# Forming the hidden-activation sums of the FFN down product on GpSimd in place of VectorE

**Trace summary.** One profiled execution on the slowest core, in us unless ns is written; L12 is line 12 of the kernel. 1 busy time (PEld: TensorE's weight loads), 2 busy tenths in 40 slices (PEclk: granted clock), 3 DMA queues, 4 the chain that ended last, 5 costly groups with the idle time before them and its releaser, 6 DMA issues.

```text
span 2438.9 us, 46139 instructions
## 1 busy us (share of the span) xinstructions
PE 2249.0 (92%) x17463; PEld 2183.0 (90%) x17463; DVE 1800.3 (74%) x2859; ACT 991.8 (41%) x1482; POOL 418.4 (17%) x298
## 2 busy tenths in 40 slices
PE   7999998677799988999999999998899999899994
PEld 7999987555699987999999999997899999899994
DVE  5332367676533445988888888889999989989977
ACT  5222242243211333544444444444454544444443
POOL 2434353344244331300000000000000000000000
PEclk9999999899899999999999999998999999999997
DMA  6222343477422232433333333334555555545554
GB/s 239 87 87 86 98 134 118 140 259 261 175 87 86 86 146 97 159 116 131 122 131 124 128 129 121 118 128 150 151 174 155 152 133 159 151 118 156 143 163 132
DMA packets 99887, 337.07 MB, mean 138 GB/s; under 512 B 13521, under 2 KB 29938, under 8 KB 98354
## 3 DMA queue, kind: packets, MB, share of 16 engines
q1 hardware_dynamic: 84528, 279.75, 34.4%
q0 software_dynamic: 11472, 37.40, 7.7%
q10 hardware_dynamic: 3762, 18.21, 2.0%
HBM read 286.07 MB, written 49.23 MB: 137 GB/s over the span
## 4 chain that ended last, share of the span: by engine, by line
PE 54%; issue 26%; POOL 10%; DVE 7%; DMA 2%; ACT 1%; SPq 1%; POOLq 0%; DVEq 0%; ACTq 0%
PE psum L2512 25%; PE psum L2465 25%; POOL hl L560 9%; DMA page_rows<-in_pool_n 1%; DMA page_cols<-in_pool_t 1%; SPq L450 1%; PE psum L2297 1%; PE psum L2020 1%; DVE up_units L1739 0%; PE psum L2194 0%; DVE square L1200 0%; DVE x_out L2007 0%; PE psum L2247 0%; DVE hl_blocks L1748 0%; DVE hidden_sums L1828 0%
## 5 line engine op out<-in xcount | busy, mean ns | idle before, releaser
L2020 PE MATMUL psum<-xg,hl 128*128 128x272 f32 x4128 | 531.6, 291 | 31.5 <-DVE xg L1163 20.3
L2020 PEld LDWEIGHTS psum<-xg,hl 128*128 128x128 f32 x4128 | 527.9, 191 | 34.2 <-POOL hl L560 20.9
L987 ACT CAST hl_blocks<-up_units 128x768 fp32r<-128x768 f32 x248 | 207.3, 836 | 622.7 <-PE psum L2512 344.9
L560 POOL TENSOR_TENSOR hl<-raw,hl 128x1024 fp32r<-128x1024 f32 x128 | 316.5, 2474 | 561.3 <-ACT hl L613 465.8
L1748 DVE TENSOR_TENSOR hl_blocks<-up_units,hl_blocks 128x768 fp32r<-128x768 f32 x248 | 236.6, 954 | 87.4 <-ACT hl_blocks L987 87.3
L2465 PE MATMUL psum<-x_terms,hl_blocks 128*128 128x272 f32 x1890 | 266.8, 288 | 0.0
L592 POOL DMA_DIRECT2D x_keep<-down_out x37 | 31.6, 855 | 1328.3 <-DVE down_out L1941 1328.3
L2465 PEld LDWEIGHTS psum<-x_terms,hl_blocks 128*128 128x128 f32 x1890 | 248.8, 188 | 0.0
L613 ACT CAST hl<-raw 128x1024 fp32r<-128x1024 f32 x100 | 104.5, 1047 | 350.5 <-PE psum L2020 271.2
L2512 PE MATMUL psum<-hidden_terms,hl_blocks 128*128 128x272 f32 x1536 | 220.4, 292 | 28.6 <-issue 14.5
L2512 PEld LDWEIGHTS psum<-hidden_terms,hl_blocks 128*128 128x128 f32 x1536 | 204.7, 191 | 30.8 <-issue 14.8
(11 more groups left out here) (330 smaller groups left out, 3435.5 us busy)
## 6 DMA issues: line engine op xcount, KB each, us to landing
up_units<-in_w_stream SPq DMA_DIRECT2D x248, 512.0 KB, 3.8
raw<-in_w_stream SPq DMA_DIRECT2D x128, 512.0 KB, 3.6
page_cols<-in_pool_t SPq DMA_DIRECT2D x128, 192.0 KB, 5.9
x_keep<-down_out POOLq DMA_DIRECT2D x37, 544.0 KB, 6.4
h_keep<-hidden_out SPq DMA_DIRECT2D x32, 544.0 KB, 3.0
hidden_in<-h_keep SPq DMA_DIRECT2D x32, 544.0 KB, 3.9
page_rows<-in_pool_n POOLq DMA_DIRECT2D x128, 128.0 KB, 4.4
x<-in_x_t ACTq DMA_DIRECT2D x4, 1088.0 KB, 12.3
```

Source lines behind the costliest of these rows:

```text
L560: nc.gpsimd.tensor_tensor(HL[s % 2][:, 1, :, :], RAW[:, s, :, :], HL[s % 2][:, 0, :, :].bitcast(F32), ALU.subtract).then_inc(w_lo, 1)
L987: nc.scalar.copy(HLA[r % 2][:, 0, :, :], UW[:, r % 4, 2:8, :]).then_inc(u_hi, 1)
L2020: last = mm(PSUM[:, s + half, 0:HALF], HL[slot][:, wp, blk, :], src[:, xp, k, HALF * half:HALF * (half + 1)], start=start and n == 0, stop ...
```

**Old kernel.**

| what | value |
|---|---|
| median of 3 runs | 2438.11 us (2438.01 to 2439.27) |
| profiled execution | 2440.78 us, span 2438.9 us |
| TensorE busy | 2249.0 us (92%) |
| VectorE busy | 1800.3 us (74%) |
| ScalarE busy | 991.8 us (41%) |
| GpSimd busy | 418.4 us (17%) |

**Task.**

```python
def layer_tail(x, mix, mk, mv, norm_mem_g, w_mem_q, w_mem_o, norm_ffn_g, w_ffn_up, w_ffn_down):
    x = x + mix
    x = x + memory_attend(rms_norm(x, norm_mem_g), mk, mv, w_mem_q, w_mem_o)
    hf = rms_norm(x, norm_ffn_g)
    return x + jnp.square(jax.nn.relu(hf @ w_ffn_up)) @ w_ffn_down
...
y_prompt = rms_norm(xp, final_norm_g)
y_sample = rms_norm(xs, final_norm_g)
```

**Patch.** The three instructions that form the sums of a hidden pair move, with their waits and signals, from VectorE's program to GpSimd's. GpSimd makes those of pairs 0 to 3 first. Then, in its loop over the rounds, it makes those of pair r + 1 before it waits for round r's output and issues that round's accumulating transfer. VectorE's program loses form_sums and its three calls; the shapes, the buffers and the order of the arithmetic stay.

```diff
--- before.py
+++ after.py
@@ -583,8 +583,36 @@
                 for s in range(4):
                     unit_low(i, s)
 
+            def hidden_differences(p):
+
+                i, src = p % 8, HIN[p % 2]
+                pool.wait_ge(ld_hin[p % 2], UNIT_LOADS + 16 * (p // 2 + 1))
+                pool.wait_ge(w_used, form_after(p))
+                nc.gpsimd.tensor_tensor(HAR[i][:, 1:3, 1, :], src[:, 1:3, :], src[:, 0:1, :].to_broadcast([P, 2, HALF]), ALU.subtract)\
+                    .then_inc(h_step, 1)
+
+            def hidden_fifth(p):
+
+                i = p % 8
+                pool.wait_ge(h_step, 2 * p + 1)
+                nc.gpsimd.tensor_tensor(HAR[i][:, 3, 1, :], HIN[p % 2][:, 2, :], HAR[i][:, 1, 1, :], ALU.add).then_inc(h_step, 1)
+
+            def hidden_second(p):
+
+                i = p % 8
+                pool.wait_ge(h_step, 2 * p + 2)
+                nc.gpsimd.tensor_tensor(HAR[i][:, 0, 1, :], HIN[p % 2][:, 3, :], HAR[i][:, 3, 1, :], ALU.subtract).then_inc(h_sum, 1)
+
+            for p in range(4):
+                hidden_differences(p)
+                hidden_fifth(p)
+                hidden_second(p)
             pool.wait_ge(st_x, 16)
             for r in range(DOWN_ROUNDS):
+                if 4 <= r + 1 < DOWN_PAIRS:
+                    hidden_differences(r + 1)
+                    hidden_fifth(r + 1)
+                    hidden_second(r + 1)
                 if r in DIRECT:
                     continue
                 o = ROUND_OUT[r]
@@ -1794,26 +1822,6 @@
                 for d in range(2):
                     stt(HO[:, d, :], HO[:, d, :], 0.0, RX[:, :], ALU.max, ALU.mult).then_inc(u_relu, 1)
 
-            def hidden_differences(p):
-
-                i, src = p % 8, HIN[p % 2]
-                dve.wait_ge(ld_hin[p % 2], UNIT_LOADS + 16 * (p // 2 + 1))
-                dve.wait_ge(w_used, form_after(p))
-                tt(HAR[i][:, 1:3, 1, :], src[:, 1:3, :], src[:, 0:1, :].to_broadcast([P, 2, HALF]), ALU.subtract)\
-                    .then_inc(h_step, 1)
-
-            def hidden_fifth(p):
-
-                i = p % 8
-                dve.wait_ge(h_step, 2 * p + 1)
-                tt(HAR[i][:, 3, 1, :], HIN[p % 2][:, 2, :], HAR[i][:, 1, 1, :], ALU.add).then_inc(h_step, 1)
-
-            def hidden_second(p):
-
-                i = p % 8
-                dve.wait_ge(h_step, 2 * p + 2)
-                tt(HAR[i][:, 0, 1, :], HIN[p % 2][:, 3, :], HAR[i][:, 3, 1, :], ALU.subtract).then_inc(h_sum, 1)
-
             def hidden_terms_lo(p):
 
                 i = p % 8
@@ -1834,14 +1842,6 @@
                     if FORM_AT[p] + 1 == q:
                         hidden_terms_lo(p)
                         hidden_sums_lo(p)
-
-            def form_sums(q):
-
-                for p in range(DOWN_PAIRS):
-                    if FORM_AT[p] == q:
-                        hidden_differences(p)
-                        hidden_fifth(p)
-                        hidden_second(p)
 
             def up_pair(j, first, final):
 
@@ -1866,7 +1866,6 @@
                     up_sums_lo(j, r)
                     if final:
                         form_lo(r - 5)
-                        form_sums(r - 5)
                 up_first_out(j)
                 up_sums(j, 5)
 
@@ -1968,7 +1967,6 @@
                         down_last_out(r)
                     up_sums(0, n + 2)
                     form_lo(q)
-                    form_sums(q)
                     continue
                 for r in before:
                     up_middle_out(SEVEN + r)
```

**Effect.** Slower: a run takes 0.72% more time than it did.

The changed kernel took 2455.8 us (median of 4 runs, 2451.8 to 2459.32) beside 2438.06 us for the kernel before: a ratio of 1.0072 (95% interval 1.0057 to 1.0088), about 17.7 us slower. The prediction was 2448 us in a range of 2435 to 2464. The profiled execution took 2451.8 us with a span of 2450.2.

The account below looks back on a forecast made before the run. VectorE was taken to bound the start of the down phase and TensorE the rest. About 8 us from eight or nine early pairs plus 2 us from 23 later rounds made 10 us: 2448 us, range 2435 to 2464.

Parts of the forecast that it names:

- The rival: Down phase: GpSimd makes the sums later, delaying ScalarE's casts and the weights; the experiments put it at about 2456 us with late signals.
- VectorE sets the end at the start, TensorE later: Down phase: VectorE is the limit from 1680 to 1800 us; later TensorE is, leaving VectorE some 0.7 us per four-unit round.
- eight or so: Pairs formed up to 1800 us: relieving VectorE of 1.60 us per pair would alone give back about 9 us.
- each holds the other off: VectorE and GpSimd delay each other: a 128x544 VectorE sum of about 0.73 us took 2.80 beside a GpSimd subtraction.
- nearly all: Down phase: nearly all VectorE work can be held off, so it loses up to 2.55 us per pair in place of 1.60.
- The price of a pair: Three GpSimd instructions take about 2.55 us per pair, all lost by VectorE in place of 1.60: net 0.95 us more.
- The early term: Start of the down phase: eight or nine pairs cost about 8 us directly.
- The late term: The 23 later rounds: about 6 us of excess, most of it regained, counted as 2 us.
- most back where TensorE pauses: Later rounds: VectorE regains most of the about 6 us during TensorE's pauses, leaving 2 us.
- The excess of a round: Each of 23 later rounds needs about 0.95 us more where 0.7 is free: 0.25 us over.
- Lateness of the sums: Possible extra, unsized: GpSimd's wait for a gap between VectorE's instructions may delay ScalarE's cast of the sums.

**Why the prediction was right, and where its sum was off.**

**The main cause.** The three sums per hidden pair left VectorE, but each GpSimd instruction that took their place held off a VectorE instruction, and VectorE is the limit in the first part of the down phase and close to it later (busy 96.49 of 100 us before the change). In the timeline of the changed kernel the three GpSimd instructions of a pair (1.36, 0.85 and 0.83 us) lengthened three VectorE instructions by 2.10 us together, where 1.60 us had been taken away. That GpSimd's instructions alone can do it was shown with VectorE's program left as it was and GpSimd instructions of the same sizes added on data that nobody uses: 2482.2 us beside 2436.97. The rival, that GpSimd hands the sums over too late, was met by leaving the sums out altogether: 2431.06 us (beside 2436.97) with the signal to ScalarE at once, and 2431.47 us (beside 2438.31) with GpSimd busy on one-column memsets for 3 us before each signal. Taking the sums off VectorE was worth about 6 us, and GpSimd's making them took about 24: those 6 and the 17.7 us by which the kernel ended up slower.

**The books of VectorE.** Its busy time over the whole kernel is 1759.0 us with the sums left out, 1800.3 in the kernel before and 1819.3 in the changed kernel: the sums made on VectorE cost it 41.3 us, the hold of the sums made on GpSimd 60.3 us, or 1.9 us per pair. With the sums on both engines it is 1857.8 us, which puts the hold at 57.5 us over the kernel before, 1.8 us per pair. The net of 19.0 us is near the loss of 18.2 us that the two traces show from the last matmul group of the up phase on, but not because every microsecond of work costs one of time. Up to the ninth of GpSimd's transfers (one a round) VectorE's busy time grew by 6.5 us (142.91 to 149.40) and the time by 10.8; from there to the last transfer its busy time grew by 11.7 us (522.83 to 534.53) and the time by 7.4. VectorE idled 4.3 us more early and 4.3 us less late, and the two cancel. (In the groups of the kernel before the three instructions add up to 51.3 us, and only 41.3 went away with them; records of neighbouring instructions overlap, and the rest of the difference stays open.)

**The step "VectorE sets the end at the start, TensorE later": right.** With the sums left out, all that was gained lay before the ninth transfer, and a later round took 21.05 us as before. The size of that gain was put at about 9 us for "eight or so" pairs, though eight times 1.60 is 12.8; the trace gave 4.2 + 4.4 = 8.6 us, so the figure came out near while its product did not give it.

**The step "each holds the other off": right, and read from the trace of the kernel before.** There a VectorE sum of 128x544 took 2.80 us in place of 0.73 when it fell beside a GpSimd subtraction. The prediction said that "nearly all" of VectorE's work in this phase is of the kind that is held. The changed kernel shows the exception as well; its timeline of VectorE and GpSimd:

```profile
1682.66 1.73 POOL L591 TENSOR_TENSOR hidden_sums_raw<-hidden_in 128x544 f32<-128x544 f32 x1 [2.67 <-DMA hidden_in<-h_keep]
1683.10 0.43 DVE L1815 TENSOR_TENSOR hidden_out<-psum,half_sum 128x272 f32<-128x272 f32 x1
1683.45 1.25 DVE L1816 TENSOR_TENSOR hidden_out<-half_sum,half_sum 128x272 f32<-128x272 f32 x1
1684.47 0.84 POOL L598 TENSOR_TENSOR hidden_sums_raw<-hidden_in,hidden_sums_raw 128x272 f32<-128x272 f32 x1
1684.61 0.99 DVE L1817 TENSOR_TENSOR hidden_out<-half_sum,half_sum 128x272 f32<-128x272 f32 x1
```

The first VectorE instruction reads one input from PSUM and keeps its 0.43 us right beside GpSimd's; the next, of the same size with both inputs in SBUF, takes 1.25 us and ends 0.3 us after GpSimd's. The Trainium skill, SBUF — State Buffer, in the section SBUF: two separate sides, calls the pair of ports that VectorE and GpSimd share an exclusive lock held for a whole instruction, and counts a VectorE instruction with two SBUF inputs among those that need it, against a GpSimd instruction that reads SBUF. These rows agree: the hold goes by whole instructions, and the PSUM reader passes.

**The price of a pair: too high, by two errors that partly cancel.** The prediction scaled 2.40 us per 1024 columns to 1.27 + 0.64 + 0.64 = 2.55 us and let VectorE lose all of it, for a net loss of 0.95 us after the 1.60 saved. The three instructions took 1.36 + 0.85 + 0.83 = 3.04 us in the middle of the phase, so the short ones cost more than their share of columns; but each begins partly before a VectorE instruction is held, and VectorE lost 1.9 us of busy time by the hold where it had been relieved of 1.3, net 0.6 us. The forecast's 0.95 is over half as much again.

**The early term: 8 us forecast, 10.8 measured, of another make.** The forecast let eight or nine pairs lose their net 0.95 us each. VectorE's extra work up to the ninth transfer was only 6.5 us; 2.4 of that and 2.3 us of the loss lie before the first transfer, where GpSimd makes sums beside VectorE's last work of the up phase. The other 4.3 us are idle time of VectorE, a term that the forecast does not have. They lie between the fifth and the ninth transfer, which took 87.50 us in place of 79.18. VectorE was busy 81.16 us of it in place of 77.22, and TensorE's granted clock was 0.96 over this stretch in place of 1.00. Waits in the changed kernel, 1742 to 1790 us (us in total, times, longest):

```profile
PE psum L2509 <- DVE hl_blocks L1776: 3.9, 2, 1.9
DVE hl_blocks L1776 <- ACT hl_blocks L1015: 3.0, 2, 1.5
DVE hl L1783 <- ACT hl L1021: 1.0, 1, 1.0
```

TensorE twice stood still for low parts that the held VectorE had not made. Behind each of these pauses part of its work ran at the lower of its two clock levels: the granted clock was 0.81 from 1749.1 to 1758.1 us and 0.76 from 1770.3 to 1777.4. VectorE then waited 4.0 us for casts of ScalarE, which follow TensorE. In the kernel before none of these three waits occurs in this stretch. The clock alone would be worth about 3.5 us (an estimate: 0.04 of 87.5 us). That it made VectorE's idle time is read from these rows; no run sets it apart. With the GpSimd instructions added to the kernel before, VectorE idled in the same stretch no more than before (86.13 busy of 88.09 us, beside 77.22 of 79.18), and the whole loss there was its longer busy time.

**The late term was mis-sized: 2 us forecast, 7.4 measured.** With the early one this is where the sum of 10 us in place of 17.7 went wrong. From the ninth transfer to the last the changed kernel took 579.35 us, the kernel before 571.96 and the one without the sums 573.54, so that 5.8 us come from the hold and about 1.6 us from a pause of TensorE that was longer in both than in the kernel before.

The step that failed: the later rounds were to lose about 6 us, of which VectorE would get "most back where TensorE pauses". It did not. An ordinary round took 21.37 us in place of 21.05, so two take 0.64 more. The two rounds around TensorE's second pause took 52.06 us in place of 51.60, or 0.46 more: the pause gave back 0.2 us. Around the first pause they took 51.51 us, beside 51.49 without the sums, so there the 0.6 us did come back. Some 0.8 us in all is a small part of 6.

The excess of a round, 0.25 us forecast and 0.32 measured, was near by luck. The forecast took 0.95 us of extra work less 0.7 us of free time. In one round of the changed kernel VectorE was busy 20.86 us in place of 20.30, that is 0.56 us more, and its idle time fell only from 0.75 to 0.48 us. So less than 0.3 us of the "free" 0.7 could be used, and the net price was too high by about as much as the slack was.

With the sums of pairs 0 to 8 back on VectorE the kernel took 2446.06 us beside 2436.97 and was just as long behind the ninth transfer (579.61 us), so the late loss stands by itself and is no echo of the early one.

**Lateness of the sums plays no part.** The prediction named it as a possible extra. ScalarE's cast of the sums in the changed kernel never waited for them (mean 1098 ns as before; idle before it 0.0 us in all 32 together, and 0.5 in the kernel before):

```profile
L1082 ACT CAST hidden_sums<-hidden_sums_raw 128x1088 fp32r<-128x1088 f32 x32 | 35.1, 1098 | 0.0
```

**What to carry to other kernels.**

An idle GpSimd is no free second VectorE. Before elementwise work is moved there, look in the trace for a place where both already run and see how long the VectorE instruction beside it became: here the three GpSimd instructions of a pair cost VectorE more (1.9 us) than the moved work had (1.3 us). The rows suggest that such a move could pay where VectorE has slack that it can really use, or reads PSUM at that moment; no run here shows a case that pays. Slack is not simply idle time: of 0.75 us idle in a round 0.48 stayed idle even when VectorE had become the limit. And relief of an engine is worth only what the stretches give in which it is the limit, here about 6 us of 2438; leaving the moved work out altogether gives that ceiling in one run. Where TensorE pauses, look at what follows the pause too: here two pauses of about 1.9 us were followed by stretches with a granted clock of 0.81 and 0.76.

**What the runs showed of the hardware that was not expected.**

A VectorE instruction with one input in PSUM kept its 0.43 us beside a GpSimd instruction that stretched the next one to 1.25. The records of one-column GpSimd memsets with no wait between them overlap: 90 of them took 3.03 us, about 34 ns each, although each record is 103 ns long, so a delay built from them comes out at a third of the sum of its parts. GpSimd's short sum of 272 columns took 0.83 us at best, beside 0.44 on VectorE. The Trainium skill, GPSIMD Engine Reference, section 3 (Performance versus the Vector engine), gives a measured ratio of 1.96 for a two-input sum of 2048 columns; 0.83 / 0.44 = 1.9 agrees.
